# Seven half-size products for the down projection of a hybrid transformer layer

### Which function is being tuned?

```python
up = rmsnorm(x, g_ffn_pre) @ ffn_w_up
ext = jnp.concatenate([conv_hist, up], axis=1)
c = ffn_conv_b
for j in range(CONV_W):
    c = c + ext[:, j: j + T] * ffn_conv_w[j]
act = jax.nn.gelu(c[..., :D_FF], approximate=True) * c[..., D_FF:]
x = x + rmsnorm(act @ ffn_w_down, g_ffn_post)
```

### What was edited?

The down projection is computed as seven products on halves: rows 0 to 511 and 512 to 1023, output columns 0 to 511 and 512 to 1023, and inner blocks taken in pairs (even, odd). The seven products need sums of the weight halves and of the activation halves. GpSimd makes the weight sums for the 11 pairs of blocks during the gate and output projections (loaded by SyncE, stored to a DRAM tensor `wsum`), and the activation sums during the up projection (`asum`). The down stage then runs 7 x 11 steps of one 128x1024 operand pair (512 rows of activations beside 512 columns of weights) through six buffers, into seven PSUM banks; VectorE evicts and combines the products in SBUF. The sample rows keep their own passes in the eighth bank. The loads of the gate weights, the gains, the first up weights and the residual rows are reordered in SyncE's program.

```diff
+            def load_pair(m):
+                b = PAIR_BUF[m]
+                if pairs_in(m) > 1:
+                    sp.wait_ge(pair_out[b], PAIR_OUT[b] + 32 * (pairs_in(m) - 1))
+                for x in range(2):
+                    sp.dma_start(w_pair[b][:, x, :], w_dn[2 * m + x]).then_inc(pair_in[b], 16)
...
             for i, n in enumerate(ORDER):
...
+                if i in (0, 2, 4):
+                    load_pair(8 + i // 2)
+                if i == 5:
+                    sp.wait_ge(pair_out[3], PAIR_OUT[3] + 32 * 4)
+                    for a in range(2):
+                        for h in range(2):
+                            load_quarter(0, a, h)
...
+                rows, weights = ((even[:, 0:DQ], w_dn[2 * m][:, 0:DQ]), (odd[:, 0:DQ], w_dn[2 * m + 1][:, 0:DQ]),
+                                 (asum[m, :, 1, :], wsum[m, :, 1, DQ:D]), (asum[m, :, 2, :], wsum[m, :, 0, DQ:D]),
+                                 (asum[m, :, 0, :], wsum[m, :, 0, 0:DQ]), (asum[m, :, 3, :], w_dn[2 * m + 1][:, DQ:D]),
+                                 (odd[:, DQ:TP], wsum[m, :, 1, 0:DQ]))[n]
...
+            def pair_sums(m):
+                b = PAIR_BUF[m]
+                w11, w12, w21, w22 = (w_pair[b][:, x, c * DQ:(c + 1) * DQ] for x in range(2) for c in range(2))
+                pool.wait_ge(pair_in[b], PAIR_IN[b] + 32 * pairs_in(m))
+                pool.tensor_tensor(w11, w12, w11, ALU.subtract).then_inc(pair_step, 1)
...
+                pool.tensor_tensor(w12, w22, w12, ALU.subtract).then_inc(pair_step, 1)
...
+                pool.tensor_tensor(w22, w22, w11, ALU.subtract).then_inc(pair_step, 1)
...
+                pool.tensor_tensor(w21, w22, w21, ALU.subtract).then_inc(pair_step, 1)
...
+                for x in range(2):
+                    pool.dma_start(wsum[m, :, x, :], w_pair[b][:, x, :]).then_inc(pair_out[b], 16)
+            for m in range(8):
+                pair_sums(m)
...
+            def row_sums(i):
+                a11, a21, a12, a22 = (cact[x][:, c * DQ:(c + 1) * DQ] for x in range(2) for c in range(2))
+                pool.wait_ge(row_out, i * 16 + ROW_OUT)
+                pool.tensor_tensor(row_sum[:, 0, :], a21, a22, ALU.add).then_inc(row_step, 1)
+                pool.tensor_tensor(row_sum[:, 2, :], a11, a21, ALU.subtract).then_inc(row_step, 1)
...
+                pool.dma_start(asum[bass.ds(i, 1)].rearrange("o p q c -> (o p) q c"), row_sum[:, :, :]).then_inc(row_out, 16)
...
+            def passes(s, n, t):
+                hi, lo, m = d_hi[s % NWD], d_lo[s % NWD], s % FM
+                rows = slice(t * P, (t + 1) * P)
+                for j, (x, w) in enumerate(((hi, hi), (hi, lo), (lo, hi))):
+                    mm = pe.matmul(PS[:, bank_of(n, t), :], x[:, 0, rows], w[:, 1, :], start=(m == 0 and j == 0), stop=(m == FM - 1 and j == 2))
+                return mm
...
+            for n in range(7):
+                for m in range(FM if n < 6 else FM - LATE):
+                    s = n * FM + m
+                    pe.wait_ge(wd_lo_done, s + 1)
+                    for t in range(4):
...
+                        mm = passes(s, n, t)
...
+                    if n == 0:
+                        if m == 1:
+                            pe.wait_ge(wd_lo_done, 4)
...
+            def evict(n, t):
+                c11, v, u3, c22 = left(t)
...
+                if n == 0:
+                    last = dve.tensor_copy(v, ps)
+                elif n == 1:
+                    last = dve.tensor_tensor(c11, ps, v, ALU.add)
+                elif n == 3:
+                    last = dve.tensor_tensor(u3, ps, v, ALU.add)
+                elif n == 6:
+                    last = dve.tensor_tensor(u3, u3, ps, ALU.subtract)
+                else:
+                    if n == 4:
+                        dve.tensor_tensor(c22, ps, u3, ALU.add)
+                    last = dve.tensor_tensor(v, ps, v, ALU.add)
...
+            for t in range(4):
+                evict(6, t)
+                final_rows(5 + t)
```

More of the change, by code:

```diff
@@ L295, in build @@
         CW_ = 2 + TP + NB * 6
[L296 to L303, removed]
+        row_sum = sb("row_sum", [P, 4, DQ])
+        sb("row_sum_room", [P, 1152])
+        CEXT = sb.end()
         cext = [sb(f"cext{i}", [P, CW_]) for i in range(2)]
@@ L333, in build, with operand @@
-        sb, sb_ = at(Y + 4 * HK * T), at(Z + 4 * HK * T)
-        gfin = sb("gfin", [P, D])
[L335 to L340, removed]
+        def operand(offset, row, at_row):
+            width = [P, at_row + 2, row]
+            kinds = (("stage", F32), ("hi", F32R), ("lo", F32R))
+            return [at(offset + 4 * 2 * row * i)(f"down_{kind}_{offset}", [P, 2, row], dt)[:, :, 0:DQ] for i, (kind, dt) in enumerate(kinds)]
@@ new lines, in build @@
+        d_slots = [operand(offset, row, 0) for offset, row in ((Z, T), (Y, T), (HT + 8704, DQ), (HT + 20992, DQ), (TW, DQ), (TW + 24 * DQ, DQ))]
+        d_stage, d_hi, d_lo = ([slot[i] for slot in d_slots] for i in range(3))
+        sb = at(HT)
+        s_both = sb("s_both", [P, 2, FM, 2 * TS], F32R)
+        s_stage = sb("s_stage", [P, 2, FM, TS])
+        assert sb.end() <= HT + 8704
+        sb = at(CEXT)
+        y_tile = [sb(f"y_tile{n}", [P, D]) for n in range(4)]
+        y_tile += [at(o + 4 * 6 * T + 4 * D * i)(f"y_tile{4 + 2 * j + i}", [P, D]) for j, o in enumerate((Z, Y)) for i in range(2)]
@@ new lines, in build, with bank_of @@
+        s_left = at(Z + 4 * HALF)("s_left", [TS, DQ])
+        fsum = at(PNAT)("fsum", [TS, D])
+        sb = at(Z + 4 * KC * T)
+        gfin = sb("gfin", [P, D])
+        fjunk = sb("fjunk", [P, D])
+        DOWN_ORDER = (0, 1, 2, 3, 8, 4, 5, 6, 7)
+        NWD, LATE = 6, 4
+        NDOWN = 7 * FM
+        w_pair = [at(o)(f"w_pair{i}", [P, 2, D]) for i, o in enumerate((Z + 4 * KC * T, V + 4 * KC * HALF, V + 4 * KC * HALF + 8 * D, TW))]
+        PAIR_BUF = (0, 1, 2, 0, 1, 2, 0, 3, 3, 3, 3)
+        def bank_of(n, t):
+            return (2 + 4 * n + t) % 7
@@ L342, in build, with pairs_in @@
+        def pairs_in(m):
+            return sum(1 for x in PAIR_BUF[:m + 1] if x == PAIR_BUF[m])
         PS = ctx.enter_context(nc.psum_tensor("PS", [P, 8, 512], F32))
@@ L542, in build @@
         wo_free = ba_done
+        pair_in, PAIR_IN = (sv_in[0], sv_in[1], sv_in[2], ba_in), (16 * NB, 16 * NB, 16 * NB, 16)
+        pair_out, PAIR_OUT = (ats_out, act_out[0], act_out[1], ats_out), (16, 0, 0, 16 + 32 * 3)
+        ACT_OUT = 32 * 2
+        pair_step, row_step, row_out = par_turned, ident_in, const_in
+        PAIR_STEP, ROW_STEP, ROW_OUT = 1, 16, 16 * 8
+        d_in = wd_in + [sv_in[0], sv_in[1]]
+        D_IN = (0, 0, 0, 0, 16 * NB + 32 * 3, 16 * NB + 32 * 2)
+        smp_in, SMP_IN = sv_in[2], 16 * NB + 32 * 2
+        s_evac, S_EVAC = t_hi_done, U0 + 8
         wq_in = ((tw_in[0], tw_in[1]), (sk_in[0], sk_in[1]))
@@ L721, in _ @@
             load_ga(1)
[L723 to L727, removed]
-            sp.wait_ge(c_turned, 4 + 1)
+            def load_pair(m):
[4 more added lines that the diff above has]
+                    sp.dma_start(w_pair[b][:, x, :], w_dn[2 * m + x]).then_inc(pair_in[b], 16)
+            sp.wait_ge(s_sample, SAMPLE0 + NB)
+            load_pair(0)
+            sp.wait_ge(c_turned, 4 + 1)
+            load_pair(1)
+            load_pair(2)
+            load_ga_half(2, 0)
+            load_pair(3)
+            load_ga_half(2, 1)
+            load_pair(4)
+            load_pair(5)
+            load_ga_half(3, 0)
+            load_pair(6)
+            load_ga_half(3, 1)
+            for b in (1, 2):
+                sp.wait_ge(pair_out[b], PAIR_OUT[b] + 32 * 2)
             for k in range(KC):
@@ L801, in _, with load_down @@
-            sp.wait_ge(w_lo, 7 * FC - 5 + U0)
-            sp.wait_ge(w_sum, 4 * FC + U0)
+            def load_down(s):
+                n, m = divmod(s, FM)
+                even, odd = acts[2 * m * P:(2 * m + 1) * P, :], acts[(2 * m + 1) * P:(2 * m + 2) * P, :]
+                rows, weights = ((even[:, 0:DQ], w_dn[2 * m][:, 0:DQ]), (odd[:, 0:DQ], w_dn[2 * m + 1][:, 0:DQ]),
+                                 (asum[m, :, 1, :], wsum[m, :, 1, DQ:D]), (asum[m, :, 2, :], wsum[m, :, 0, DQ:D]),
+                                 (asum[m, :, 0, :], wsum[m, :, 0, 0:DQ]), (asum[m, :, 3, :], w_dn[2 * m + 1][:, DQ:D]),
+                                 (odd[:, DQ:TP], wsum[m, :, 1, 0:DQ]))[n]
+                if s >= NWD:
+                    sp.wait_ge(wd_lo_done, s - NWD + 1)
+                if n < 2:
+                    sp.wait_ge(act_out[n], ACT_OUT + 16 * (m + 1))
+                elif n == 2:
+                    sp.wait_ge(row_out, ROW_OUT + 16 * (m + 1))
+                sp.dma_start(d_stage[s % NWD][:, 0, :], rows).then_inc(d_in[s % NWD], 16)
+                sp.dma_start(d_stage[s % NWD][:, 1, :], weights).then_inc(d_in[s % NWD], 16)
@@ L803, in _ @@
+            by_pair = acts.rearrange("(m x p) t -> x p m t", x=2, p=P)[:, :, :, TP:T]
+            sp.wait_ge(p_done, 7 * (FC - 1) + 2 + U0)
```

(238 more changed lines are left out.)

98 lines of the change are left out of this document (30 added, 68 removed).

### What did one profiled run look like?

The page is one execution under the profiler, slowest core; times in us unless marked ns, Lnnn a source line. Parts: engine busy times, 40 slices in busy tenths (PEclk is TensorE's granted clock), DMA queues, the critical chain, the costliest instruction groups (busy, mean ns, idle before and its releaser), DMA issues.

```text
span 1505.3 us, 25418 instructions
## 1 busy us (share of the span) xinstructions
PE 1473.0 (98%) x9528; PEld 1364.3 (91%) x9528; DVE 951.4 (63%) x1558; ACT 592.2 (39%) x1092; POOL 382.9 (25%) x328
## 2 busy tenths in 40 slices
PE   7999999999999999999989999999999999999997
PEld 7889999999999999988779999999999997888775
DVE  6575475567676661255597777777777875464644
ACT  7234233233333341144354443445434444343432
POOL 1124234241477610000222344323443320000000
PEclk9999999999999999999999999999999999999999
DMA  7234455461344433032145566656642258665561
GB/s 269 62 110 134 122 173 199 151 186 46 102 142 127 134 113 113 29 112 84 46 136 175 188 225 220 208 182 209 225 152 77 72 166 297 211 216 177 170 228 67
DMA packets 145783, 227.74 MB, mean 151 GB/s; under 512 B 14003, under 2 KB 116401, under 8 KB 144799
## 3 DMA queue, kind: packets, MB, share of 16 engines
q1 hardware_dynamic: 136679, 203.97, 42.7%
q0 software_dynamic: 8736, 22.08, 3.9%
q10 hardware_dynamic: 288, 0.59, 0.1%
HBM read 196.46 MB, written 74.34 MB: 180 GB/s over the span
## 4 chain that ended last, share of the span: by engine, by line
PE 89%; DVE 5%; ACT 2%; DMA 2%; issue 1%; SPq 0%; ACTq 0%; DVEq 0%
PE PS L1351 29%; PE PS L1179 16%; PE PS L1430 13%; PE PS L1074 9%; PE PS L1307 5%; PE PS L1055 5%; PE PS L1131 2%; PE PS L1103 1%; PE PS L1425 1%; PE PS L1117 1%; PE PS L1279 1%; PE PS L1036 1%; DMA as_stage<-acts 1%; PE PS L1087 1%; PE PS L1027 1%
## 5 line engine op out<-in xcount | busy, mean ns | idle before, releaser
L1351 PE MATMUL PS<-h_lo,wr_hi 128*128 128x264 f32 x1056 | 216.6, 285 | 0.0
L1351 PEld LDWEIGHTS PS<-h_lo,wr_hi 128*128 128x128 f32 x1056 | 165.0, 189 | 0.0
L2413 DVE TENSOR_TENSOR wd_lo<-wd_stage,wd_hi 128x1024 fp32r<-128x1024 f32 x66 | 80.8, 1224 | 119.3 <-ACT as_hi L1819 119.0
L1351 PE MATMUL PS<-t_hi,wr_hi 128*128 128x264 f32 x704 | 149.4, 290 | 3.1 <-issue 2.3
L1351 PE MATMUL PS<-h_hi,wr_hi 128*128 128x264 f32 x704 | 146.9, 289 | 3.8 <-DVE cext L2441 3.5
L1351 PE MATMUL PS<-t_hi,wr_lo 128*128 128x264 f32 x704 | 145.3, 284 | 0.0
L1818 ACT ACTIVATE wd_hi<-wd_stage 128x1024 fp32r<-128x1024 f32 x66 | 69.8, 1058 | 132.2 <-PE PS L1430 76.6
L1351 PEld LDWEIGHTS PS<-h_hi,wr_hi 128*128 128x128 f32 x704 | 109.7, 190 | 6.8 <-DVE cext L2441 3.4
L1351 PEld LDWEIGHTS PS<-t_hi,wr_hi 128*128 128x128 f32 x704 | 109.9, 189 | 4.0 <-issue 3.6
L1430 PE MATMUL PS<-wd_hi,as_hi 128*128 128x512 f32 x352 | 108.6, 390 | 2.0 <-DVE as_lo L2416 2.0
L1351 PEld LDWEIGHTS PS<-t_hi,wr_lo 128*128 128x128 f32 x704 | 109.9, 188 | 0.0
(11 more groups left out here) (321 smaller groups left out, 3589.1 us busy)
## 6 DMA issues: line engine op xcount, KB each, us to landing
wd_stage<-in_ffn_w_down SPq DMA_DIRECT2D x66, 512.0 KB, 3.6
tw_stage<-in_ffn_w_up SPq DMA_DIRECT2D x88, 256.0 KB, 4.5
out_k_s<-in_cache_k_w SPq DMA_DIRECT2D x8, 2044.0 KB
out_v_s<-in_cache_v_w SPq DMA_DIRECT2D x8, 2044.0 KB
qb<-zs SPq DMA_DIRECT2D x24, 512.0 KB, 5.3
acts<-cact POOLq DMA_DIRECT2D x22, 528.0 KB, 9.7
tw_stage<-in_w_in SPq DMA_DIRECT2D x20, 512.0 KB, 4.1
as_stage<-acts SPq DMA_DIRECT2D x44, 192.0 KB, 4.0
```

The source lines that it names most:

```text
L1351: last = pe.matmul(PS[:, bank + b, 0:BH], w[slot][:, k, :], x[:, k, b * BH:(b + 1) * BH], start=(k == 0 and j == 0), stop=(k == HK - 1 and ...
L2413: dve.tensor_tensor(wd_lo[slot][:, :], wd_stage[slot][:, :], wd_hi[slot][:, :].bitcast(F32), ALU.subtract)
```

### What were the times without the change?

| what | before |
|---|---|
| median of 3 runs | 1505.72 us (1505.62 to 1506.26) |
| profiled execution, its own time | 1506.98 us |
| its span | 1505.3 us |
| PE busy | 1473.0 us (98%) |
| PEld busy | 1364.3 us (91%) |
| DVE busy | 951.4 us (63%) |
| ACT busy | 592.2 us (39%) |
| POOL busy | 382.9 us (25%) |
| DMA packets, bytes | 145783, 227.74 MB |
| PE share of the chain that ended last | 89% |

### What happened to the run time?

The edit cost 1.3% of the run time.

The changed kernel takes 1524.66 us (median of 4, 1522.88 to 1528.74) against 1505.67 us before: ratio 1.0131, 95% interval 1.0115 to 1.0147. It is slower by 19 us, where 1486 us was forecast. The profiled execution took 1525.49 us, its span is 1523.8 us.

The account below looks back on a forecast made before the run. The prediction took TensorE to bound the down projection, VectorE and ACT mostly keeping ahead. It summed 1505.7 - 29.9 + 11 = 1487 us, and 1486 as the three losses may overlap; range 1477 to 1497.

Parts of the forecast that it names:

- 132 fewer matmuls at 0.227 us, 29.9 us less: Down projection: seven products take 924 matmuls of 128x512 instead of 1056, removing 29.9 us directly from the path setting the end.
- 3 us at the start, for the fourth split: First product's second step: TensorE waits for the fourth split, behind VectorE's last convolution steps, about 3 us.
- 6 us more in the tail: Kernel end: tiles 4 to 7 all finish with the seventh product; VectorE takes them one after another, 6 us lost.
- 2 us where the loads of the residual rows or the new sums get in the way: Third loss set against the gain: some 2 us wherever these loads get in the way.
- Weight sums hidden in the gate and output projections: GpSimd's 11 times four 128x512 operations, about 7 us a pair with stores, expected hidden where it is nearly idle.
- Sums of activations hidden, since they take 6 us of every 42: Up projection: GpSimd's activation sums take 6 us of every 42 and were expected to cost nothing.
- the 11 us set aside: Total added back for the three losses: tail 6 us, start about 3 us, loads some 2 us.
- The strongest way to the other side: GpSimd's sums and stores slow VectorE in output and up projections; each of 22 channel steps loses 1.5 us: 1519 us.
- The chance of 0.06 for a slower kernel: Whole kernel: slower was given 0.06, within 0.2% 0.04, faster by over 0.2% 0.90.

### Why was the prediction wrong?

The main cause of the measured outcome: in the up projection GpSimd's four sums of activations run just where VectorE has a convolution step with two SBUF operands ahead of the eviction that TensorE waits for. Three of the sums follow each other without a pause and keep the step out (4.10 instead of 1.33 us). TensorE waits 2.7 us, ten times (27.0 us), and behind five of these waits runs some 3 us at 1.2 GHz; until the down projection starts, 38.8 us are lost. It is shown from both sides: with the sums cut to 16 columns and all waits and stores kept, the kernel took 1487.98 us instead of 1524.66, and three GpSimd additions alone, put into the kernel before at that place, made it 1531.21 us instead of 1505.94.

Point by point:

- **132 fewer matmuls at 0.227 us, 29.9 us less.** Right in mechanism; the down projection's TensorE stretch shrank by 25.4 us (262.8 to 237.4). Of the 4.5 us missing, 1 us is the longer wait in this stage (3.0 against 2.0) and 1.3 us the 12 matmuls behind it (4.03 us in the chain instead of 2.72). The rest fits TensorE's pace: between 1300 and 1400 us, where it was busy throughout at the full clock in both kernels, it ran 437 matmuls and not 443. Why it is slower is not shown.
- **3 us at the start, for the fourth split.** Right: 3.0 us in the trace. The kernel before had a wait of 2.0 us elsewhere in this stage, so 1 us of it is new.
- **6 us more in the tail.** Right: 14.2 instead of 9.1 us. Each of the four last tiles takes VectorE about 4.4 us, one after another, where 4.8 was assumed.
- **2 us where the loads of the residual rows or the new sums get in the way.** Not seen as such: with the sums of activations cut to 16 columns the down projection's first matmul started at 1233.1 us, before the change at 1233.4.
- **Weight sums hidden in the gate and output projections.** Right: the up projection's run of blocks began 0.5 us later (786.45 against 785.97 us), though 22 loads and 22 stores of 512 KB were added ahead of it. In these sums each GpSimd operation waits for the semaphore of the one before it.
- **Sums of activations hidden, since they take 6 us of every 42.** This is the step that failed. GpSimd's spare time was taken as the price, and the price lies in what the operations hold on VectorE while they run. VectorE's place was not looked at: in the kernel before TensorE never waited for the last eviction, but little was spare: with a pause behind each sum, a hold of 0.30 us brought a wait of 0.25 us. With the sums cut to 16 columns the kernel took 1488 us, 2 us from the predicted 1486. That closeness is luck in part: the down projection gained 25.4 us and not 29.9, and of the 11 us set aside only the 5.1 us of the tail came on top.
- **The strongest way to the other side.** It was GpSimd's sums and their stores slowing VectorE in the output and up projections, 1519 us; that is what happened, in the up projection alone and by the sums alone: with every store kept and the sums cut to 16 columns the loss was gone. The chance of 0.06 for a slower kernel was too low. The traces of before had a sign of it. The same VectorE subtraction of 128x512 took 680 ns on one source and 855 ns on another, as these two lines from 830 to 1200 us show; some of the latter ran while GpSimd was summing and took 1.17 us (at 914.20 us, for instance). GpSimd's own sums took 1298 ns at one line and 1710 at another. Engines that lengthen each other's operations do not run beside each other for free.

```profile
L2358 DVE TENSOR_TENSOR wr_lo<-ws_sum,wr_hi 128x512 fp32r<-128x512 f32 x70 | 47.6, 680 | 0.0
L2358 DVE TENSOR_TENSOR wr_lo<-tw_stage,wr_hi 128x512 fp32r<-128x512 f32 x53 | 45.3, 855 | 66.3 <-ACT wr_hi L1763 66.3
```

The Trainium skill has a rule for this ("SBUF — State Buffer", section "SBUF: two separate sides"): between a VectorE instruction with two SBUF inputs and a GpSimd instruction that reads SBUF, whichever starts first has the ports that they share for its whole instruction, and the other is fully blocked. The trace agrees: the step with two SBUF operands stood 2.77 us, and the eviction with one operand in PSUM and one in SBUF took its usual 0.42 us while the fourth sum was under way. The measurements go further than the rule, which speaks of one instruction: three GpSimd operations without a pause kept the step out until the third was ending, in the changed kernel and in the kernel before with three additions put in.

What stays open: why VectorE did not get in between GpSimd operations that followed at once here, but did so where the sums were begun behind the eviction (that kernel took 1505.03 us), and why the clock fell behind five of ten waits of the same length and not behind the others.

### What carries over to other kernels?

Spare time of GpSimd is not free time: before moving work there, look up which VectorE operations with two SBUF operands it will run against, and whether one of them stands ahead of something that the bounding engine waits for. If GpSimd must run several operations there, let each wait for the semaphore of the one just before it: two such waits let VectorE in here and were worth 31 us. And a stall of TensorE can cost more than its length: behind five of the ten here the clock was lower.

### What did the runs show of the hardware?

Three GpSimd operations of about 1.3 us each, issued without a pause, held one VectorE operation for 2.77 us; with a semaphore wait of some 0.1 us between them the hold was 0.30 us, and GpSimd's next operation was held instead (2.20 us). With the sums begun behind the eviction, the first one while VectorE was busy, the engines took turns even without such a wait, and VectorE steps of 1.33 us took 2.37. Behind five of ten waits of about 2.7 us the granted clock of TensorE was 0.50 for about 3 us, which cost 1.5 us on top each time, and behind the other five it stayed at 1.00. With the three additions in the kernel before it fell behind four of ten waits of 1.95 us. In the kernel with the sums begun behind the eviction, where TensorE waited 1.1 us at a time, it stayed at 1.00 in all ten.
